# Experts fetched four slots by 32 tokens, their values added through 32-column matrices, and the mixers rewritten

## The chip, the cores and the metric

One core of one Trainium2 chip runs the whole program; the other cores are idle. The time is device microseconds of one execution, and the median of three runs of the kernel before is 1766.53 us (1764.23 to 1768.35). Everything is float32.

## The reference, cut to what matters

The program is a trunk of two layers over 256 tokens of 1024 channels. Each layer is a mixer and a channel mixer, each behind an RMS norm whose result is scaled and shifted by vectors that a product with `ada_w` gives (the modulation, 6 x 1024 columns a layer). Layer 0's mixer is attention with 8 heads beside a pooling mixer; layer 1's is a gated convolution of width 3. The channel mixer chooses, for every token and each of 8 heads, 16 of 16,384 experts by two top-16 searches over 128 keys, and then computes

```
expert = e1 * PEER_N_KEYS + e2
g = jax.nn.softmax(vs, axis=-1)
act = jax.nn.gelu(jnp.einsum('td,thkd->thk', xc, u_tab[expert]), approximate=False)
return jnp.einsum('thk,thkd->td', (g * act).astype(xc.dtype), v_tab[expert])
```

So each token needs 128 rows of `u` and 128 of `v`, 4 KB each. That is 256 x 2 x 128 rows of 8 KB, or 536.9 MB.

## The kernel before

The tokens are worked in two chunks of 128 (a token on each partition); a chunk of a layer is a visit, v = 0 to 3. The host joins each expert's `u` and `v` into a row of 8 KB. One slot (the same place in the expert list of all 128 tokens) is fetched by one indirect DMA of 128 rows, 1 MB, into one of nine places of `ring`. POOL issues these 512 gathers in order (line 465), each as soon as the values of the gather nine before are added (`summed`).

The slots go in pairs. DVE multiplies each of the two fetched `u` halves with the token's `h2` and sums (L1057), ACT takes the gelu of the two sums (L817), and DVE multiplies with the gates (L1043) and lays each factor on the diagonal of a 128x128 matrix (L1048). PE then multiplies the diagonal with the `v` half, two products of 512 columns a slot, into the banks `acc` (L644). All other work is cut into named stages, and one list, `order`, sets the order of every engine: the stages are woven between the pairs by the numbers of `COST`. DVE and ACT handle each pair of slots ahead of the stages that PE handles before it (`order_ahead`).

Weights come through SP's queue in pieces of 1 MB, 512 columns of half the rows (L419), so each partition gets four runs of 2 KB. Five places (`wring`) hold them, and the nine of `ring` too until gathers need them. PE's products with them are L484 (input, output and query), L507 (modulation, four products of 32 columns side by side) and L517 (spreading its row over partitions). A query is computed with tokens on partitions, transposed (L492) and multiplied with the keys (L629). Routing a head on DVE is `route` three times, `pick` and `gate` (lines 992 to 1037). Ahead of the first gather stand the modulation of layer 0, both norms, the input product of chunk 0, its attention, its output product, and the routing of two heads.

## Time and profile before

| what | value |
|---|---|
| median of the three runs | 1766.53 us |
| the profiled execution, its span | 1764.2 us |
| PE, DVE, ACT, POOL busy | 1435.3, 1181.2, 225.3, 567.5 us |
| DMA moved | 671.48 MB, 381 GB/s over the span |
| gathers' queue, weights' queue | 75.5% and 20.3% of 16 engines' span |

The profiled execution is one program run, and its span is the time from its first to its last instruction. Shares of engines are busy time over the span. A queue's share is the time that its packets took on the 16 DMA engines. A stretch of the span (a window) has its own busy times, which is where a bound is read.

### The profile page before, as it was taken

How to read it: one execution, taken by the hardware profiler on the slowest of the kernel's cores; microseconds unless marked ns; L12 is line 12 of the kernel's file. 1: busy time of each engine (PE TensorE's matmuls, PEld its weight loads, DVE VectorE, ACT ScalarE, POOL GpSimd, SP SyncE). 2: the span in 40 equal slices, each digit the busy share in tenths (PEclk: the TensorE clock that was granted, in tenths of full speed). 3: DMA queues.
4: the chain of work that ended last, by engine and by line, in shares of the span. 5: the costliest groups of instructions: out<-in, count | busy, mean ns of one | idle time of the engine just before them, and what ended most of it. 6: DMA issues, size and time to landing. Idle time of an engine off the chain costs nothing.

```text
span 1764.2 us, 12481 instructions
## 1 busy us (share of the span) xinstructions
PE 1435.3 (81%) x3640; PEld 610.3 (35%) x3640; DVE 1181.2 (67%) x3204; ACT 225.3 (13%) x537; POOL 567.5 (32%) x516
## 2 busy tenths in 40 slices
PE   5988898888887776988896779989888776777776
PEld 1433353433332222433342234344333332222222
DVE  2336956799998445446658853659999975666665
ACT  0211140122111000000001100001111200000000
POOL 0001333433333122323333323333333344444442
PEclk8999899999999888999999889999999889999999
DMA  9987989899998999999999889999998989999996
GB/s 363 377 321 263 388 325 367 354 400 394 411 409 305 406 405 408 413 410 413 413 413 418 338 335 411 411 403 399 342 381 333 354 339 422 422 421 421 421 422 274
DMA packets 141064, 671.48 MB, mean 381 GB/s; under 512 B 10668, under 2 KB 11436, under 8 KB 75460
## 3 DMA queue, kind: packets, MB, share of 16 engines
q0 software_dynamic: 73728, 536.90, 75.5%
q1 hardware_dynamic: 66980, 132.73, 20.3%
q10 hardware_dynamic: 288, 1.05, 0.2%
q8 instruction: 29, 0.48, 0.1%
q14 instruction: 39, 0.32, 0.0%
HBM read 669.60 MB, written 1.05 MB: 380 GB/s over the span
## 4 chain that ended last, share of the span: by engine, by line
PE 38%; DVE 28%; DMA 25%; issue 8%; SPq 1%; ACT 1%; POOL 0%; POOLq 0%; DVEq 0%; ACTq 0%
PE p_acc L644 20%; DMA t_ring<-in_uv,t_ids 17%; PE p_g L484 13%; DVE t_ring L1057 7%; DMA t_wring<-in_ada_w 4%; DVE t_diag L1048 3%; DMA t_wring<-in_conv_w_in 3%; DVE t_hm L994 2%; PE p_g L507 2%; PE p_t L492 1%; DVE t_i L993 1%; DMA t_ring<-in_ada_w 1%; DVE t_hm L1020 1%; DVE t_hm L1023 1%; DVE t_sub L1025 1%
## 5 line engine op out<-in xcount | busy, mean ns | idle before, releaser
L644 PE MATMUL p_acc<-t_ring,t_diag 128*128 128x512 f32 x2048 | 994.8, 634 | 239.0 <-DVE t_diag L1048 238.9
L465 POOL DMA_INDIRECT t_ring<-in_uv,t_ids x512 | 567.3, 1108 | 1173.6 <-PE p_acc L644 990.6
L1057 DVE CUSTOM_DVE_ANT_0 t_ring<-t_ring,t_h 128x1024 f32<-128x1024 f32 x512 | 616.4, 1224 | 289.9 <-DMA t_ring<-in_uv,t_ids 286.0
L644 PEld LDWEIGHTS p_acc<-t_ring,t_diag 128*128 128x128 f32 x2048 | 401.3, 202 | 805.4 <-issue 462.8
L484 PE MATMUL p_g<-t_wring,t_hT 128*128 128x512 f32 x480 | 217.2, 597 | 8.3 <-DMA t_wring<-in_conv_w_in 7.5
L817 ACT ACTIVATE t_gel<-t_dots 128x2 f32<-128x2 f32 x256 | 51.9, 203 | 1238.7 <-DVE t_dots L1057 1238.7
L1048 DVE TENSOR_SCALAR t_diag<-t_ident,t_coef 128x128 f32<-128x128 f32 x512 | 123.8, 284 | 21.3 <-PE p_acc L644 12.4
L484 PEld LDWEIGHTS p_g<-t_wring,t_hT 128*128 128x128 f32 x480 | 91.2, 191 | 124.0 <-issue 112.9
L871 DVE SCALAR_TENSOR_TENSOR t_modsum<-t_adab,t_ident,p_g 128x512 f32<-128x512 f32 x24 | 17.9, 747 | 109.8 <-PE p_g L507 109.7
L507 PE MATMUL p_g<-t_wring,t_silu 128*32 128x512 f32 x304 | 46.5, 720 | 40.6 <-DMA t_wring<-in_ada_w 40.5
L484 PE MATMUL p_g<-t_ring,t_hT 128*128 128x512 f32 x96 | 46.1, 641 | 1.4 <-ACT t_hT L700 1.4
L817 ACT ACT_TABLE_LOAD x34 | 43.6, 1283 | 0.6
L1043 DVE TENSOR_TENSOR t_coef<-t_gel,t_gates 128x2 f32<-128x2 f32 x256 | 40.0, 156 | 5.2 <-ACT t_gel L817 5.2
L484 PE MATMUL p_g<-t_wring,t_hm 128*128 128x512 f32 x96 | 42.9, 593 | 0.7 <-issue 0.7
L1057 DVE DVE_READ_ACCUMULATOR2_ANT t_dots<- 128x1 f32 x512 | 42.2, 82 | 0.0
L812 ACT ACT_TABLE_LOAD x30 | 38.5, 1283 | 0.5
L992 DVE MAX8 t_v<-t_work 128x8 f32<-128x128 f32 x64 | 18.6, 290 | 24.3 <-ACT t_work L805 23.3
L507 PEld LDWEIGHTS p_g<-t_wring,t_silu 128*32 128x32 f32 x304 | 7.9, 117 | 69.2 <-DMA t_wring<-in_ada_w 37.1
L629 PE MATMUL p_s<-t_keyT,t_work 128*128 128x128 f32 x128 | 18.3, 286 | 14.6 <-ACT t_work L797 14.6
L484 PEld LDWEIGHTS p_g<-t_ring,t_hT 128*128 128x128 f32 x96 | 19.6, 207 | 26.2 <-issue 24.0
L517 PE MATMUL p_g<-t_modsum,t_ones 128*128 128x512 f32 x48 | 27.0, 657 | 0.0
L986 DVE TENSOR_TENSOR t_work<-p_g,t_mod 128x512 f32<-128x512 f32 x8 | 5.5, 689 | 31.4 <-PE p_g L484 31.4
(123 smaller groups left out, 672.2 us busy)
## 6 DMA issues: line engine op xcount, KB each, us to landing
t_wring<-in_ada_w SPq DMA_DIRECT2D x38, 1024.0 KB, 16.1
t_wring<-in_conv_w_in SPq DMA_DIRECT2D x24, 1024.0 KB, 32.5
t_wring<-in_peer_w_q SPq DMA_DIRECT2D x22, 1024.0 KB, 16.3
t_ring<-in_ada_w SPq DMA_DIRECT2D x10, 1024.0 KB, 14.2
t_ring<-in_uv,t_ids POOLq DMA_INDIRECT x512, 10.6
t_wring<-in_conv_w_out SPq DMA_DIRECT2D x8, 1024.0 KB, 33.5
t_ring<-in_ab_w_in SPq DMA_DIRECT2D x6, 1024.0 KB, 14.3
t_wring<-in_ab_w_in SPq DMA_DIRECT2D x4, 1024.0 KB, 12.3
```

The source lines that it names most:

```text
L465: nc.gpsimd.indirect_dma_start(out=ring[:, n % RING, :], out_offset=None, in_=a[f"uv{layer}"], in_offset=bass.IndirectOffsetOnAxis(ap=ids[ ...
L484: last = nc.tensor.matmul(bank[:, :], lhsT[:, kk, :], weights_at(n)[:, k, :], start=kk == 0, stop=kk == KC - 1)
L507: last = nc.tensor.matmul(bank[32 * q:32 * q + 32, :], silu32[:, k, :], weights_at(n)[:, q, :], start=half == 0, stop=half == 1, tile_posi ...
L517: nc.tensor.matmul(bank[:, :], ones[:, 0:1].to_broadcast([P, P]), modsum[:, i % 2, :], start=True, stop=True).then_inc(mod_done, 1)
L644: last = nc.tensor.matmul(acc[half][:, :], diag[:, n % 2, s, :], ring[:, j % RING, D + half * NT:D + (half + 1) * NT], start=g == 0 and s ...
L812: nc.scalar.activation(gat, gat, ACT.Exp).then_inc(gexp, 1)
L817: nc.scalar.activation(gel[:, n % 2, :], dots[:, n % 2, :], ACT.Gelu).then_inc(gelued, 1)
L992: link(nc.vector.max(best[:, 0:8], values))
L994: link(nc.vector.match_replace(spare, best[:, 0:8], values, LOWEST))
L1043: link(nc.vector.tensor_tensor(coef[:, n % 2, :], gel[:, n % 2, :], gates[:, v % 2, g * GS:(g + 1) * GS], ALU.mult))
L1048: last = nc.vector.tensor_scalar(diag[:, n % 2, s, :], ident[:, :], coef[:, n % 2, s:s + 1], None, ALU.mult)
L1057: last = nc.vector.tensor_tensor_reduce(out=ring[:, j % RING, 0:D], in0=ring[:, j % RING, 0:D], in1=h2[:, v % CHUNKS, :], scale=1.0, scala ...
```

## The change

- A gather now fetches four slots of 32 tokens: partition 32s + i holds slot s of token i of a block of 32. Four gathers cover four slots of the chunk, as before; their count (512) and size (1 MB) stay.
- DVE's dot product reads `hrep`, in which each block of 32 tokens stands four times (PE products with the identity, stage `hrep`). The gates and expert numbers of a head are brought to the new partitions by 16 small products (stage `relay`) and two ACT copies; POOL spreads the gates over a 32x32 identity (`wg`).
- The factors are no longer laid out by DVE: ACT scales two 128x32 pieces of `wg` by the gelu (`wt`). PE multiplies each with the `v` half; the two slots and two halves of a pair go to four different column groups.
- The ring has eight places, freed by pairs; the weights' ring three, and weights never use the gathers' ring. The host lays every weight piece out so that a partition reads one run of 8 KB. POOL zeroes the gathers' ring first, and SP's constants for attention wait for that.
- The input product of layer 0 runs for both chunks before attention. Norms scale on ACT, and shift and scale are applied while copying the transposed chunk. The convolution and the query are computed with channels on partitions. Stages are placed by `lane` in stretches of pairs.
- Code for a dense part of the experts is there, with `DENSE = 0` it does nothing.

```diff
-SPARE_GROUPS = 3
-RING = 9
-WR = 5
+DENSE = 0
+RING = 8
+LEAD = RING // GS
+WR = 3
...
+    for layer in range(LAYERS):
+        va, vb, g0 = CHUNKS * layer, CHUNKS * layer + 1, GG * CHUNKS * layer
...
+        lane(lookups(va, range(2, PH)), g0 + 2, g0 + 2 + HG * (PH - 2))
+        lane(lookups(vb, range(PH)), g0 + 20, g0 + 50)
...
+            lane(mods(layer + 1, (0, 1)), g0 + 50, g0 + 64)
+            lane(mods(layer + 1, (2, 3, 4)), g0 + 64, end)
...
+    order = mods(0, (0, 1)) + normed(0, 0) + normed(1, 0) + [("in", 0), ("in", 1), ("qknorm", 0), ("in", 2), ("in", 3)]
+    order += [("qkT", 0, i) for i in range(2)] + [("pool", 0), ("poolout", 0), ("qknorm", 1)]
+    order += between(attention(0), mods(0, (2, 3, 4)), 2) + [("qkT", 1, i) for i in range(2)]
+    order += projection(0) + [("pool", 1), ("poolout", 1)]
+    order += normed(0, 1) + queries(0, [0]) + between(routing(0, [0]), queries(0, [1]) + replicas(0), 1)
+    order += [("wg", 0, 0)] + routing(0, [1])
...
+            nc.gpsimd.memset(ring[:, :, :], 0.0).then_inc(rows_zeroed, 1)
...
+                if n < LEAD:
+                    wait_full(pool, "poolout", 1)
+                    wait_full(pool, "qkT", 1, 1)
+                else:
+                    wait_summed(pool, n - LEAD)
...
+                for half in range(2):
+                    bank = bank_of("acc", v, half)
+                    for s in range(GS):
+                        u = GS * n + s
+                        b = (u + 2 * half) % QUAD
+                        last = nc.tensor.matmul(bank[BLK * b:BLK * b + BLK, :], wt[:, n % 2, s, :],
+                                                ring[:, u % RING, D + half * NT:D + (half + 1) * NT],
...
-                for s in range(GS):
-                    last = nc.vector.tensor_scalar(diag[:, n % 2, s, :], ident[:, :], coef[:, n % 2, s:s + 1],
-                                                   None, ALU.mult)
-                last.then_inc(diag_ready, 1)
...
+                nc.scalar.activation(gel[:, n % 2, :], dots[:, n % 2, :], ACT.Gelu).then_inc(gelued, 1)
+                if n >= 2:
+                    wait_summed(act, n - 2)
+                act.wait_ge(gelued, n + 1)
+                for s in range(GS):
+                    u = GS * g + s
+                    last = nc.scalar.activation(wt[:, n % 2, s, :], wg[:, (PH * v + u // PK) % 2, u % PK, :], ACT.Copy,
+                                                scale=gel[:, n % 2, s:s + 1])
+                last.then_inc(weighed, 1)
```

The first place is the head of SP's queue. Before, it reads (`in_ada_w` are modulation weights, `in_ab_w_in` those of the input product; `t_wring` and `t_ring` the two rings):

```order
L410 DMA t_cols<-in_cols 128x44
L419 DMA t_wring<-in_ada_w 128x4x512 x2
L424 DMA t_ident<-in_ident 128x128
L426 DMA t_adab<-in_ada_b 24x512 [waits s_zeroed]
L419 DMA t_wring<-in_ada_w 128x4x512 x3
L419 DMA t_ring<-in_ada_w 128x4x512
L432 DMA t_mod<-in_norm_mix_g 128x1024
L432 DMA t_mod<-in_norm_ffn_g 128x1024
L433 DMA t_x<-in_x 128x2x1024
L419 DMA t_ring<-in_ada_w 128x4x512 x2
L419 DMA t_ring<-in_ab_w_in 128x4x512 x6
```

and after:

```order
L490 DMA t_wring<-in_ada 128x2048
L497 DMA t_x<-in_x 128x2x1024
L490 DMA t_wring<-in_ada 128x2048
L500 DMA t_ring<-in_poolm 128x1536 [waits s_rows_zeroed]
L501 DMA t_ring<-in_pool_w 128x512
L502 DMA t_cells<-in_bias 128x384
L503 DMA t_keyT<-in_keyT 128x512
L504 DMA t_iota<-in_iota 128x128
L505 DMA t_ident<-in_ident 128x32
L490 DMA t_wring<-in_ada 128x2048 [waits s_part_used]
L490 DMA t_wring<-in_ada 128x2048 [waits s_full2]
```

Fourteen pieces stood there without waiting for a product; now three do, and the fourth stands behind a wait for the zeroing and six constants, and then each behind the product three pieces earlier.

The second place is DVE in the stretch of gathers alone. A pair before (`s_row_in4` and the like say that a gather has landed; the second row of each dot product reads its sum out):

```order
L1057 ISA t_ring,t_dots<-t_ring,t_h 128x1024 [waits s_row_in4]
L1057 ISA t_dots 128x1
L1057 ISA t_ring,t_dots<-t_ring,t_h 128x1024 [waits s_row_in5]
L1057 ISA t_dots 128x1
L1043 TENSOR_TENSOR t_coef<-t_gel,t_gates 128x2 [waits s_gelued]
L1048 TENSOR_SCALAR t_diag<-t_ident,t_coef 128x128 [waits s_summed,s_chain]
L1048 TENSOR_SCALAR t_diag<-t_ident,t_coef 128x128
```

and after, one pair and the half of the next:

```order
L1297 ISA t_ring,t_dots<-t_ring,t_hrep 128x1024 [waits s_row_in4,s_weighed]
L1297 ISA t_dots 128x1
L1297 ISA t_ring,t_dots<-t_ring,t_hrep 128x1024 [waits s_row_in5]
L1297 ISA t_dots 128x1
L1297 ISA t_ring,t_dots<-t_ring,t_hrep 128x1024 [waits s_row_in6,s_weighed]
```

The coefficient and the two diagonals have left DVE; its first dot product of a pair now waits for ACT's scaling of the pair two before.

## Rows read from the trace of the kernel before

**Rows 1.** The page: span, busy times, GB/s in 40 slices, the two large queues.

```profile
span 1764.2 us, 12481 instructions
...
PE 1435.3 (81%) x3640; PEld 610.3 (35%) x3640; DVE 1181.2 (67%) x3204; ACT 225.3 (13%) x537; POOL 567.5 (32%) x516
...
GB/s 363 377 321 263 388 325 367 354 400 394 411 409 305 406 405 408 413 410 413 413 413 418 338 335 411 411 403 399 342 381 333 354 339 422 422 421 421 421 422 274
...
q0 software_dynamic: 73728, 536.90, 75.5%
q1 hardware_dynamic: 66980, 132.73, 20.3%
```

**Rows 2.** Busy time of each engine by stretch (the first line names the columns).

```profile
core 0: us, PE busy (x) PEld busy (x) DVE busy (x) ACT busy (x) POOL busy (x), PEclk, DMA share, GB/s
160.00:1751.00 1591.00, 1296.85 (x3141) 552.77 (x3140) 1114.39 (x3009) 198.69 (x469) 562.45 (x507) 0.94 0.98 389
1239.00:1425.00 186.00, 151.48 (x347) 66.15 (x346) 176.67 (x545) 40.42 (x72) 65.01 (x61) 0.92 0.91 349
1425.00:1720.00 295.00, 219.86 (x474) 86.10 (x473) 181.33 (x419) 11.99 (x59) 124.25 (x119) 0.99 1.01 415
```

**Rows 3.** The page's costliest groups: line, engine, tiles, count | busy, mean ns | idle.

```profile
L644 PE MATMUL p_acc<-t_ring,t_diag 128*128 128x512 f32 x2048 | 994.8, 634 | 239.0 <-DVE t_diag L1048 238.9
...
L1057 DVE CUSTOM_DVE_ANT_0 t_ring<-t_ring,t_h 128x1024 f32<-128x1024 f32 x512 | 616.4, 1224 | 289.9 <-DMA t_ring<-in_uv,t_ids 286.0
...
L1048 DVE TENSOR_SCALAR t_diag<-t_ident,t_coef 128x128 f32<-128x128 f32 x512 | 123.8, 284 | 21.3 <-PE p_acc L644 12.4
...
L1043 DVE TENSOR_TENSOR t_coef<-t_gel,t_gates 128x2 f32<-128x2 f32 x256 | 40.0, 156 | 5.2 <-ACT t_gel L817 5.2
```

**Rows 4.** DMA issues: count, KB, median us to landing; last line, the gathers.

```profile
t_wring<-in_ada_w SPq DMA_DIRECT2D x38, 1024.0 KB, 16.1
...
t_ring<-in_peer_w_q SPq DMA_DIRECT2D x2, 1024.0 KB, 9.0
...
DMA to landing us min/median/max: 5.3/10.6/18.0
```

**Rows 5.** Timeline of PE up to the first gather: start, us, instruction.

```profile
6.46 1.94 PE L507 MATMUL p_g<-t_wring,t_silu 128*32 128x512 f32 x8 [6.46 <-DMA t_wring<-in_ada_w]
...
44.44 16.01 PE L484 MATMUL p_g<-t_ring,t_hT 128*128 128x512 f32 x32 [0.69 <-ACT t_hT L700]
...
81.95 1.04 PE L507 MATMUL p_g<-t_ring,t_silu 128*32 128x512 f32 x8
...
102.74 13.97 PE L484 MATMUL p_g<-t_ring,t_hm 128*128 128x512 f32 x32 [0.20 <-DVE t_mod L884]
...
137.47 1.16 PE L629 MATMUL p_s<-t_keyT,t_work 128*128 128x128 f32 x8 [0.69 <-ACT t_work L797]
```

**Rows 6.** ACT groups by shape: copies out of the transpose bank.

```profile
L700 ACT ACTIVATE t_hT<-p_t 128x512 f32<-128x512 f32 x16 | 8.9, 594 | 59.6 <-PE p_t L492 59.6
...
L743 ACT ACTIVATE t_keep<-p_t,t_cols 128x128 f32<-128x128 f32 x8 | 2.3, 402 | 0.0
```

**Rows 7.** Memset groups of DVE, then of POOL, by shape.

```profile
L836 DVE MEMSET t_adab<- 128x512 f32 x1 | 0.5, 485 | 0.9 <-PEq L1132 0.9
...
L837 DVE MEMSET t_ones<- 128x1 f32 x1 | 0.1, 59 | 0.0
...
L1132 POOL MEMSET const-float32-1.0<- 128x1 f32 x1 | 0.1, 105 | 0.0
```

**Rows 8.** Timeline of DVE: head two of routing, the first dot product, the last.

```profile
149.52 0.30 DVE L992 MAX8 t_v<-t_work 128x8 f32<-128x128 f32 x1
...
159.73 1.23 DVE L1057 CUSTOM_DVE_ANT_0 t_ring<-t_ring,t_h 128x1024 f32<-128x1024 f32 x1
...
1751.13 1.23 DVE L1057 CUSTOM_DVE_ANT_0 t_ring<-t_ring,t_h 128x1024 f32<-128x1024 f32 x1 [1.22 <-DMA t_ring<-in_uv,t_ids]
```

**Rows 9.** Timeline of POOL: the first gather.

```profile
149.09 1.08 POOL L465 DMA_INDIRECT t_ring<-in_uv,t_ids  x1 [148.64 <-DVE t_ids L1026]
```

More of the change, by code:

```diff
@@ new lines, in normed, with attention, projection @@
+    def normed(v, which):
+        return [("norm", v, which), ("normT", v, which, 0), ("normT", v, which, 1)]
+    def attention(c):
+        steps = []
+        for i in range(HEADS + 2):
+            steps += [("score", c, i)] if i < HEADS else []
+            steps += [("probT", c, i - 1)] if 0 <= i - 1 < HEADS else []
+            steps += [("value", c, i - 2)] if i >= 2 else []
+        return steps + [("attout", c), ("attT", c)]
+    def projection(v):
+        steps = [("out", v, i) for i in range(OUT_TILES)]
+        return steps + [("outread", v, i) for i in range(OUT_TILES)]
@@ new lines, in convolution, with queries, routing, lookups @@
+    def convolution(v):
+        return [s for f in range(CONV_PAIRS) for s in (("conv", v, f), ("convread", v, f))]
+    def queries(v, heads):
+        return [s for h in heads for s in (("query", v, h), ("key", v, h))]
+    def routing(v, heads):
+        steps = []
+        for h in heads:
+            steps += [("route", v, h, k) for k in range(3)] + [("pick", v, h), ("relay", v, h)]
+        return steps
+    def lookups(v, heads):
+        heads = list(heads)
+        steps = queries(v, heads[:1])
+        for n, h in enumerate(heads):
+            steps += between(routing(v, [h]), queries(v, heads[n + 1:n + 2]), 1)
+        return steps
@@ new lines, in trunk @@
+    place, filled_n = {}, [0] * 8
+    for stage in order:
+        for b, key in fills(stage):
+            place[key] = (b, filled_n[b])
+            filled_n[b] += 1
+    entry, source = {}, []
+    for name, *w in order:
+        if name in ("modpart", "in", "out"):
+            keys = [(name, *w, half) for half in range(2)]
+        elif name == "conv":
+            keys = [(name, *w, part) for part in range(3)]
+        elif name in ("query", "act", "val"):
+            keys = [(name, *w)]
+        else:
+            continue
+        for key in keys:
+            entry[key] = len(source)
+            source.append(key)
@@ L248, in trunk @@
+    part_nth = {}
+    for key in source:
+        if key[0] in ("modpart", "in", "out", "conv") and key[-1] == 0:
+            part_nth[key] = len(part_nth)
     ctx = ExitStack()
@@ new lines, in bank_of, with full_of, free_of, closes @@
+        def bank_of(*key):
+            return banks[place[key][0]]
+        def full_of(*key):
+            return full[place[key][0]]
+        def free_of(*key):
+            return free[place[key][0]]
+        def closes(n):
+            v, g = divmod(n, GG)
+            return g == GG - 1 and not values_last(v)
+        def wait_summed(engine, n):
+            if closes(n):
+                wait_full(engine, "acc", n // GG, 1)
+            else:
+                engine.wait_ge(summed, n + 1 - sum(closes(m) for m in range(GG - 1, n, GG)))
@@ new lines, in mod_ @@
+                last.then_inc(free_of("mod", layer, i), 1)
+            def norm(v, which):
+                n = nth["norm", v, which]
+                if n == 0:
+                    dve.wait_ge(x_in, 16)
+                before = [s for s in nth if s[0] == "norm" and nth[s] == n - 1]
+                if before:
+                    wait_full(dve, "normT", *before[0][1:], 1)
+                src = x[:, v % CHUNKS, :]
+                link(nc.vector.tensor_tensor_reduce(out=hm[:, :], in0=src, in1=src, scale=1.0, scalar=0.0,
```

1628 lines of the change are left out of this document (914 added, 714 removed).

## The prediction

> **What bounds the kernel now.** I read the page first, then the stretches, then three timelines. On the page the reader is to see that no engine is full (PE 81%, DVE 67%) while the two large DMA queues together took 95.8% of the 16 engines' time: 75.5% for 536.90 MB of gathers, 20.3% for 132.73 MB of weights and constants [rows 1]. Where nothing but gathers runs, the last 40ths of the span show 421 to 422 GB/s, so one gather of 1.0486 MB takes 2.49 us there. The queues also give a price per byte: 1764.2 x 0.755 / 536.90 = 2.48 us per MB for gathers (8 KB rows), 1764.2 x 0.203 / 132.73 = 2.70 us per MB for weights (2 KB rows), 8.8% more; a 1 MB weight piece is so put at 2.49 x 1.088 = 2.71 us.
>
> The span falls into three. Before the first dot product at 159.7 [rows 8] DMA is often idle behind a serial chain (the first gather is issued at 149.1 [rows 9]). From 160 to 1751 it moves 389 GB/s [rows 2]. From the last landing to the end it is 13 us [rows 8]. For the middle: 512 gathers x 2.49 = 1275 us; of the 122 weight pieces (ten rows of the view from x38 to x2 [rows 4]) 40 belong to stages ordered ahead of the first gather, 82 x 2.71 = 222. Together 1497 of 1591 us, so 94 us are lost to something other than bytes. The stretches say to what: from 1239 to 1425, where heads are routed, DVE is busy 176.7 of 186 us and DMA falls to 349 GB/s, a loss of 186 x (1 - 349/415) = 30 us; from 1425 to 1720, with PE busy 220 of 295 us and DVE 181, DMA runs at 415 [rows 2].
>
> **The value matrices.** Now each pair of gathers costs PE 8 records (a float32 product is two) of a 128-column matrix, 994.8 us in all, or 3.9 a pair, and DVE two 128x128 diagonals and a coefficient, 123.8 + 40.0 = 164 us [rows 3]. After, a pair is four products of 32 columns in four different column groups. The same form stands in the modulation stage: four such products, eight records, took 1.04 us in a busy PE and 1.94 as the first work of the execution [rows 5]. So PE falls to 0.27 to 0.50 ms for all values, whichever holds. DVE loses its 164 us outright; ACT gets two 128x32 scalings a pair, which I put at the 128x512 copy's 0.59 us at most [rows 6], 1.2 of the 5 us that DMA needs for a pair. PE is no bound any more and I take no time for it in the middle.
>
> **DVE in the routed stretches.** One head of routing takes from 149.52 to 159.73, 10.2 us [rows 8]; a pair of dot products 2 x 1.20 plus the hand-over, 2.5 [rows 3]. The edit drops one small reduce and adds one small product per head, nothing on balance. In the order of after, groups 20 to 50 of each layer hold 30 pairs and 11 to 12 heads: 75 + 121 = 196 us of DVE in layer 0 against (60 gathers + 16 pieces) x 2.49 = 189 of DMA, and 195 against 180 in layer 1. DVE stays the bound there, but by 7 + 15, about 20 us in all.
>
> **Weights.** After there are 128 pieces, 34 ahead of the first gather and three prefetched: 91 in the middle. Each is one row of 8 KB a partition, as in a gather. The nearest row is the gather's price, 2.49 (227 us); the other bound is 2.71 (247), which I keep for the range. The Trainium skill, "DMA: Bandwidth & Descriptors", section "Why small descriptors are slow (HBM only)", puts a fixed overhead of some three cycles on a packet. By it, 67/64 against 259/256 would make the 2 KB rows 3.5% dearer, the two queues' rows say 8.8%; by the page the weights would save 8 us in the middle where I count 20, and the total would be 12 us higher.
>
> **The middle after.** 1275 + 227 = 1502 at full rate. I take 415 GB/s and not 421 for the small waits that a mixed stretch keeps [rows 2]: + 22. DVE + 20. Twelve pieces of the modulation of layer 1 stand within two groups; PE and DVE wait for them while the eight ring slots fill, + 5 for refilling (one landing of 5.3 us [rows 4]). Sum 1549; before 1591. Gain 42.
>
> **The start after.** Here the change loses. Four things: (a) SP's queue holds six constants and every piece after the third behind the zeroing of the ring by POOL, 16,384 columns. DVE's memset takes (485 - 59) / 511 = 0.83 ns a column [rows 7], so 14 us; POOL's one-column memset is 1.8 times DVE's, so up to 25. I take 14, as it is the same one write a column. The Trainium skill, "GPSIMD Engine Reference", section "3.1 Elementwise — side-by-side cycle accounting", gives 1.03 cycles an element for such loops, an estimate of 14.1 us by its clock; no run here shows it yet. The 1.5 MB of constants then land by 21 and pieces four to eight by 34: the first four modulation tiles end at 38, and both chunks are transposed and scaled (sixteen ACT copies at 0.40 [rows 6], one dot-like sum and ten small DVE steps each) by 49. (b) The input product now runs for both chunks: 64 products instead of 32. Sixteen took 16.01 us cold and 13.97 warm [rows 5], 0.87 each warm: 56 + 2 = 58, to 107. (c) Attention with six modulation tiles: the tiles' 12 pieces have three slots instead of fourteen. Three are there at 107 or soon after; the fourth can only be issued when PE has used the first, at about 116, lands 5.3 later, and eight more follow at 2.5: 141. The rest of attention and the second chunk's transposes: 146. (d) Output product 14 [rows 5], two reads, norm, transposes: 170. The transposed query is 16 products of 128 columns at 0.25 to 0.29 (four with eight records took 1.16 [rows 5]), 4 us, then keys and copies: 175. One head: 186. New behind it, and on the path: 16 relay products, two copies, and the POOL product that stands ahead of the gathers in its queue; I put these at 6 together, between 3 (the column-group rows) and 10. First gather 192, first landing 197, first dot product 198: 38 us later than before. Bounds: 185 (no slow edges, half of the relay) to 210 (memset at 25 us, cold PE).
>
> **The end.** Dots, gelu and scaling, two products, two or three reads, one store: about the same 13 us: the last pair's 3.9 us of products shrinks to 1 to 2, one store of 512 KB takes the place of smaller ones. 0, between -4 and +3.
>
> **Sum** of the profiled execution: 198 + 1549 + 13 = 1760, against 1764.2. The median of the runs shown is 1766.5, 2.3 above that span, so I forecast **1762 us**. About 3.5 us (0.2%) is what a measurement of this kernel tells from no change; the forecast lies just beyond it.
>
> **Rivals.**
> First, slower by the start: with a ring of three pieces and in-order engines, the phases (a) to (d) add up worse than by hand. For it: the third and fourth 40ths already fall to 321 and 263 GB/s before, and every microsecond of a later first gather is a microsecond of the result, since the middle is bound by bytes. Against it: the product times are read off rows. It decides from a first gather after 200, where the sum passes 1770; at 210 it is 1780.
> Second, DVE's relief is not had in the routed stretches: DVE now waits inside a head for ACT's exponential (whose table alternates with gelu's), and for the convolution's products, before its next dot products. Then the middle keeps before's 94 us of loss: 1502 + 94 = 1596, a time of about 1809. Against it: three microseconds of DVE work cover that wait, and convolution steps of 48 products (12 us, or 22 by the slow one of the two rates) are no longer than the ring and its pieces, 8 x 2.49 + 3 x 2.49 = 27 us.
> Third, the middle reaches the bytes: PE's backlog was what held DMA at 415, and DVE's heads are smoothed by the ring: 198 + 1502 + 12 + 13 and the 2.3: 1727, and some 1733 with a few waits.
> Fourth, the weights' rows bring nothing: + 20, to 1782.
>
> **How the numbers follow.** Forecast as reckoned, 1745 to 1778: 0.48. Late start, about 1785: 0.20. DVE or waits, about 1805: 0.10. Bytes alone, about 1730: 0.16. Weights no cheaper, about 1780: 0.06. Of the forecast's 0.48 a bit over half lies below 1763, 0.12 within. That gives faster 0.45, same 0.14, slower 0.41. The range that leaves out 0.1 at either side is 1725 to 1805.
>
> **What would show it.** The first gather by POOL at 192 (185 to 210), the memset at 14 us. PE busy near 0.9 ms instead of 1.4, with four records of the value product starting together. DVE near 1.07 ms. The middle from the first dot product to the last landing at 1549 with GB/s near 410, dips only in the two routed stretches with DVE above 95%. The weights' queue at 2.5 us per MB. It is wrong if the first gather comes after 200, or if the middle still runs under 395 GB/s.

## The result and the profile after

The changed kernel takes 1793.56 us (median of four runs, 1790.74 to 1803.77) where the kernel before takes 1767.44 (1764.23 to 1769.44): ratio 1.0159, with a 95% interval of 1.0128 to 1.0189. It is 1.6% slower. The forecast was 1762 us and faster; its range of 1725 to 1805 holds the time, its direction was wrong. The forecast's chances of faster and slower, 0.45 and 0.41, were nearly even.

The page of the changed kernel, with the lines that answer to [rows 1]:

```profile
span 1802.0 us, 19883 instructions
...
PE 1048.4 (58%) x7176; PEld 518.3 (29%) x7176; DVE 1035.6 (57%) x2450; ACT 409.6 (23%) x1259; POOL 627.1 (35%) x549
...
GB/s 317 70 183 216 140 384 418 421 421 390 418 385 352 421 405 316 402 421 421 422 422 420 421 421 415 420 413 397 409 421 324 343 420 422 421 421 422 421 422 312
...
q0 software_dynamic: 73728, 536.90, 72.3%
q1 hardware_dynamic: 20180, 138.07, 19.4%
```

The reader is to see three things. DVE lost 146 us of busy time, and the weights' queue went from 2.70 to 1802.0 x 0.194 / 138.07 = 2.53 us per MB, both near the forecast. PE lost 387 us and ends at 1048, where 0.9 ms was forecast. And the first five 40ths, 225 us, read 317, 70, 183, 216 and 140 GB/s where before they read 363, 377, 321, 263 and 388: the start is long and moves little.

Values on PE, from the groups of the page, answer to [rows 3]: 224.8 + 183.8 = 408.6 us where 994.8 stood. So PE's other work grew, from 440 to 640 us.

```profile
L1297 DVE CUSTOM_DVE_ANT_0 t_ring<-t_ring,t_hrep 128x1024 f32<-128x1024 f32 x512 | 628.3, 1242 | 476.5 <-DMA t_ring<-in_uv,t_ids 470.0
L816 PE MATMUL p_b<-t_ring,t_wt 128*32 128x512 f32 x1024 | 224.8, 971 | 358.7 <-ACT t_wt L1061 358.6
L816 PE MATMUL p_a<-t_ring,t_wt 128*32 128x512 f32 x1024 | 183.8, 801 | 197.8 <-ACT t_wt L1061 197.5
```

PE's timeline at the start (start, us, instruction, what ended the idle time before it). The rows are the first modulation product, two of one column (the partial sums and the bias), the input product, the first work of attention, the output product and the query:

```profile
15.02 3.64 PE L596 MATMUL p_b<-t_wring,t_silu 128*32 128x512 f32 x16 [15.02 <-DVE t_silu L1103]
...
25.52 0.59 PE L614 MATMUL p_b<-t_ones,t_modsum 128*128 128x1 f32 x2
26.04 0.58 PE L616 MATMUL p_b<-t_ident,t_adab 24*128 24x1 f32 x2
...
62.66 6.27 PE L648 MATMUL p_a<-t_wring,t_hT 128*128 128x512 f32 x8 [2.53 <-ACT t_hT L943]
...
120.27 1.04 PE L659 MATMUL p_t<-t_ident,t_ring 128*128 128x128 f32 x8
...
180.04 15.85 PE L732 MATMUL p_a<-t_wring,t_cells 128*128 128x512 f32 x32
...
206.29 6.18 PE L765 MATMUL p_t<-t_hT,t_wring 128*128 128x128 f32 x32 [2.27 <-ACT t_hT L943]
```

POOL's timeline then has the first gather, which answers to [rows 9], at 226.50:

```profile
0.74 13.75 POOL L517 MEMSET t_ring<- 128x16384 f32 x1 [0.29 <-POOLq L1421]
...
225.29 1.05 POOL L556 TENSOR_TENSOR t_wg<-t_ident,t_gs 128x512 f32<-128x512 f32 x1 [210.80 <-ACT t_gs L1039]
226.50 1.12 POOL L535 DMA_INDIRECT t_ring<-in_uv,t_ids  x1 [0.17 <-issue]
```

The last dot product starts at 1791.27, 10.7 us ahead of the end (13 before). The stretch between:

```profile
232.00:1789.00 1557.00, 859.80 (x6224) 412.67 (x6228) 972.08 (x2269) 362.58 (x1138) 607.87 (x539) 0.67 0.99 406
```

(PE, weight load, DVE, ACT and POOL busy, granted clock, DMA share, GB/s.) From the first dot product, at 234.6, to the last it is 1556.7 us, where 1591.4 stood [rows 8] and 1549 was forecast.

### The profile page after: what moved, and what is told of

It is laid out like the page before. It is cut to its first block, busy times and chain, and to the rows that moved or that the text cites. A ratio compares the mean times of both kernels' runs of the same rounds, so it can differ in the third digit from the quotient of the medians.

```text
span 1802.0 us, 19883 instructions
## 1 busy us (share of the span) xinstructions
PE 1048.4 (58%) x7176; PEld 518.3 (29%) x7176; DVE 1035.6 (57%) x2450; ACT 409.6 (23%) x1259; POOL 627.1 (35%) x549
## 3 DMA queue, kind: packets, MB, share of 16 engines
q1 hardware_dynamic: 20180, 138.07, 19.4%
HBM read 673.88 MB, written 1.05 MB: 375 GB/s over the span
## 4 chain that ended last, share of the span: by engine, by line
DMA 40%; PE 24%; DVE 21%; issue 6%; POOL 5%; ACT 3%; SPq 0%; ACTq 0%; POOLq 0%; DVEq 0%
DMA t_ring<-in_uv,t_ids 36%; DVE t_ring L1297 8%; POOL t_ring L535 4%; PE p_b L816 3%; DMA t_wring<-in_ada 3%; PE p_t L765 3%; PE p_a L816 2%; PE p_a L751 2%; PE p_a L648 2%; PE p_b L648 2%; PE p_a L732 1%; ACT t_wt L1061 1%; PE p_b L596 1%; DVE t_cand L1239 1%; PE p_b L751 1%
## 5 line engine op out<-in xcount | busy, mean ns | idle before, releaser
L1297 DVE CUSTOM_DVE_ANT_0 t_ring<-t_ring,t_hrep 128x1024 f32<-128x1024 f32 x512 | 628.3, 1242 | 476.5 <-DMA t_ring<-in_uv,t_ids 470.0
L816 PE MATMUL p_b<-t_ring,t_wt 128*32 128x512 f32 x1024 | 224.8, 971 | 358.7 <-ACT t_wt L1061 358.6
L816 PE MATMUL p_a<-t_ring,t_wt 128*32 128x512 f32 x1024 | 183.8, 801 | 197.8 <-ACT t_wt L1061 197.5
L765 PE MATMUL p_t<-t_hT,t_wring 128*128 128x128 f32 x1024 | 147.1, 312 | 10.7 <-DMA t_wring<-in_w_q 6.4
L765 PEld LDWEIGHTS p_t<-t_hT,t_wring 128*128 128x128 f32 x1024 | 142.2, 226 | 38.0 <-issue 28.6
L1061 ACT ACTIVATE t_wt<-t_wg,t_gel 128x32 f32<-128x32 f32 x512 | 136.6, 314 | 25.0 <-PE p_b L816 0.9
L751 PEld LDWEIGHTS p_a<-t_hT,t_wring 128*128 128x128 f32 x384 | 47.8, 209 | 7.1 <-issue 7.1
L751 PE MATMUL p_a<-t_hT,t_wring 128*128 128x128 f32 x384 | 48.6, 293 | 1.3 <-issue 1.3
L751 PEld LDWEIGHTS p_b<-t_hT,t_wring 128*128 128x128 f32 x384 | 45.9, 201 | 6.5 <-issue 6.4
L751 PE MATMUL p_b<-t_hT,t_wring 128*128 128x128 f32 x384 | 46.9, 286 | 1.2 <-DMA t_wring<-in_w_conv 1.2
```

Of the source, the lines that this page charges most:

```text
L751: last = nc.tensor.matmul(bank[:, at_:at_ + P], w[:, j, k, :], hT[:, k, c * P:(c + 1) * P], start=k == 0, stop=k == KC - 1)
L765: last = nc.tensor.matmul(bank[:, s * P:(s + 1) * P], w[:, s, k, :], hT[:, k, c * P:(c + 1) * P], start=k == 0, stop=k == KC - 1)
L816: last = nc.tensor.matmul(bank[BLK * b:BLK * b + BLK, :], wt[:, n % 2, s, :], ring[:, u % RING, D + half * NT:D + (half + 1) * NT], start= ...
L1061: last = nc.scalar.activation(wt[:, n % 2, s, :], wg[:, (PH * v + u // PK) % 2, u % PK, :], ACT.Copy, scale=gel[:, n % 2, s:s + 1])
L1297: last = nc.vector.tensor_tensor_reduce(out=ring[:, u % RING, 0:D], in0=ring[:, u % RING, 0:D], in1=hrep[:, v % CHUNKS, u % QUAD, :], scal ...
```

## The experiments

Two times are read in each trace: when POOL issues the first gather (the start), and how long it takes from there to the 512th (the middle). Before: 149.1 and 1591.3. After: 226.5 and 1550.6. So the change loses 77 us at the start and gains 41 in the middle. (The profiled execution of after is the longest of its four, 1803.8 us; in a second profile of it, below, at 1796.6 us, the first gather stands at 221.1, with a middle of 1548.8. Each middle here is read from one execution, so differences of 1 to 2 us mean nothing.) Each kernel was timed beside the kernel before; that one's medians were 1766.7 to 1769.1 in the jobs. The theory at the outset: the start is a serial chain on PE, each microsecond of it counts, and two causes stretch it, the memset and the small products of the modulation. The rivals: three places for weight pieces, or losses in the middle. A and B below are the theories of each expectation.

**The memset reduced** to one column of each place.

```diff
-            nc.gpsimd.memset(ring[:, :, :], 0.0).then_inc(rows_zeroed, 1)
+            nc.gpsimd.memset(ring[:, :, 0:1], 0.0).then_inc(rows_zeroed, 1)
```

> The changed kernel, but POOL zeroes one column of each ring place instead of all 16,384 columns. Theory A (the start is one serial chain, the middle is bound by bytes, so what the start gives back the time gives back): DVE's first step on the silu vector, which took 11.58 us and ended with the memset, takes 0.2 us; PE's first product starts near 7 instead of 15.0, the first gather near 217 instead of 226.5, the time falls by 8 to 12 us, to about 1784. Rival B (the start waits for weight pieces, of which only three fit): the first gather moves by less than 4 us and the time by less than 4.

Measured: 1794.67 us, ratio 1.0157 (1.0136 to 1.0177), no change against 1.0159. PE began at 6.38 instead of 15.02, but then waited for pieces, 2.07, 3.17 and 4.37 us, and the input product began at 61.0 where 62.7 to 65.4 is what traces with the memset and the same products show. The first gather came at 217.0, where A had put it, but traces with the memset have it at 218 to 228, so this says little, and the middle is 1549.1. The memset had its length and its blocking, but what stood behind it was mostly hidden by the landing of pieces: 2 to 4 us at the input product, not 8 to 12, and nothing in the time.

**The bias back on DVE**: the partial sums are read by DVE, which adds the bias, instead of by ACT; the products of L610 and L616 go.

```diff
-                        nc.tensor.matmul(bank[:, j:j + 1], modsum[:, i % 2, j * P:(j + 1) * P], ones[:, 0:1],
-                                         start=True, stop=False)
-                        last = nc.tensor.matmul(bank[:, j:j + 1], adab[0:MOD_ROWS, j * P:(j + 1) * P],
-                                                ident[0:MOD_ROWS, n:n + 1], start=False, stop=True)
+                        last = nc.tensor.matmul(bank[:, j:j + 1], modsum[:, i % 2, j * P:(j + 1) * P], ones[:, 0:1],
+                                                start=True, stop=True)
...
+                nc.vector.scalar_tensor_tensor(out=modsum[:, i % 2, :], in0=adab[:, :], scalar=ident[:, n:n + 1],
+                                               in1=bank_of("modpart", layer, i)[:, :], op0=ALU.mult, op1=ALU.add)\
```

> The changed kernel, but the modulation's bias is added by DVE when it reads the product out of PSUM, as before the change, instead of by a second set of products in PE. A: a column tile takes 2.1 us of PE instead of 4.2 and a row tile 2.0 instead of 4.1, ten tiles stand ahead of the first gather: first gather about 20 us earlier (near 206), time down by 18 to 24, to about 1772. B (the tiles wait for their weight pieces, at 2.5 us a piece): the attention stretch, 59.7 us, shrinks only to what 12 pieces need, the first gather moves by 5 to 8 us, time down by 5 to 8.

Measured: 1788.31 us, ratio 1.0118 (1.0099 to 1.0137). By the median the rival seems to have it. The two times of its trace say otherwise: first gather at 201.2, input product from 56.5, attention 43.0 us instead of 52 to 60; and a middle of 1555.4, 5 to 7 longer. The start gained about what the first theory said (20 us against 221.1), and part of it was lost later. The profiled execution, 1784.1 us, is the shortest of the four; the three others, 1788 to 1789, may have started later.

**The pieces of layer 1's modulation spread** over pairs 66 to 92, where twelve stood in two pairs.

```diff
-            lane(mods(layer + 1, (2, 3, 4)), g0 + 64, end)
+            lane(mods(layer + 1, (2, 3, 4)), g0 + 66, g0 + 92)
```

> The changed kernel, but the six modulation tiles of layer 1 that stood within two pairs (64 and 65) are spread over pairs 66 to 92. A: the stretch from 640 to 715, now at 348 GB/s with POOL waiting 29 and 25 us at a time, runs at 421; that is 75 x (1 - 348/421) = 13 us, so time down by 10 to 14. Rival C (DMA loads these pieces at any place, and the ring refills at once): within 3 us of no change.

Measured: 1778.02 us, ratio 1.0067 (1.0043 to 1.0090), 15.5 us less than after; the middle 1532.1 instead of 1550.6. The stretch 640 to 715 of after, and then of this kernel:

```profile
640.00:715.00 75.00, 50.86 (x212) 18.95 (x208) 20.07 (x43) 9.49 (x24) 13.86 (x13) 0.57 0.87 348
```

```profile
640.00:715.00 75.00, 45.26 (x244) 20.28 (x240) 33.55 (x60) 14.00 (x46) 25.43 (x23) 0.73 1.01 421
```

In after, POOL waits twice in it for the same line, the values, which PE has behind the modulation's products (between 644.5 and 701.2 PE does eight records of values, and waits 6.1, 2.1 and 4.8 us for pieces):

```profile
676.70 0.94 POOL L535 DMA_INDIRECT t_ring<-in_uv,t_ids  x1 [28.97 <-PE p_b L816]
...
703.43 1.17 POOL L535 DMA_INDIRECT t_ring<-in_uv,t_ids  x1 [24.55 <-PE p_b L816]
```

**Chunk 1's input product cut**: 24 of its 32 products are left out, so its output is not the reference's.

```diff
-                        for k in range(KC // 2):
+                        for k in range(KC // 2 if c == 0 else 1):
```

> The changed kernel, but of chunk 1's 32 input products in layer 0 only 8 are made (two of eight channel blocks a tile), so 24 x 0.86 = 20.6 us of PE are left out; queries, keys and values of chunk 1 are therefore not the reference's. A: first gather 20 us earlier and time down by 19 to 22, to about 1773: the start counts one for one. Rival D (the middle has slack of its own, set by DVE's and PE's order and not by bytes): the middle lengthens, time down by 10 or less.

Measured: 1773.51 us, ratio 1.0037 (1.0022 to 1.0053), 20 less. The input product takes 36.8 us instead of 57.6, the first gather comes at 196.2, and the middle is 1548.6, as in after: a start that is shorter by the input product alone is a result that is shorter by as much. (Against 221.1 the first gather is 25 us earlier; what is beyond the 20.8 lies in attention, 52.3 us against 54.6, and in the scatter that the next run shows.)

**The changed kernel once more**, without an edit.

> The changed kernel itself, a second time, to see which part of its first gather's time is its own and which belongs to one execution. Its profiled execution was at 1803.8 us, the others at 1790.7 to 1795.7; its first gather was issued at 226.5, and in the kernel whose only edit lies behind the first gather (spread pieces) at 218.2, with the attention stage (start of the output product less end of the input product) at 51.7 instead of 59.8 us and the granted clock of 100:150 at 0.97 instead of 0.83. Theory P (the stage is bound by TensorE, and the clock it is granted differs from execution to execution): a profiled execution with another granted clock in 100:200 and a first gather that moves with it, between 216 and 227, the rest of the span within 3 us of 1575 (the span less the first gather's time). Rival Q (the stage waits for weight pieces, and the executions differ in DMA): the first gather moves while TensorE's products keep their durations. Median 1790 to 1796 by both.

Measured: 1795.15 us, ratio 1.0145 (1.0123 to 1.0167). First gather at 221.1, middle 1548.8. The stretch 100:150 and the whole of attention (to the output product), of after, then of this execution; last, attention in the trace of the spread pieces, whose instructions are the same up to there:

```profile
100.00:150.00 50.00, 46.03 (x160) 18.96 (x162) 5.07 (x26) 12.15 (x36) 0.00 (x0) 0.83 0.58 210
120.27:180.04 59.77, 53.94 (x245) 30.14 (x244) 4.98 (x30) 15.50 (x50) 0.00 (x0) 0.66 0.61 229
```

```profile
100.00:150.00 50.00, 45.92 (x176) 19.89 (x174) 6.55 (x33) 12.99 (x38) 0.00 (x0) 0.90 0.60 214
121.43:176.02 54.59, 48.64 (x246) 27.56 (x245) 4.98 (x30) 15.61 (x50) 0.00 (x0) 0.74 0.68 250
```

```profile
122.21:173.87 51.66, 45.82 (x246) 27.44 (x244) 4.99 (x30) 15.51 (x50) 0.00 (x0) 0.78 0.70 265
```

PE is busy 92% of 100:150 in both, with more instructions done at a granted clock of 0.90 than at 0.83. Attention is the same work in all three, 245 or 246 records, and took 59.8 us at a granted clock of 0.66, 54.6 at 0.74 and 51.7 at 0.78; what is longer is PE's busy time. Traces of kernels whose instructions are the same up to the first gather have it between 218 and 228, and the clock of this stage accounts for most of it: theory P. What makes the clock differ between executions of one program is not shown.

**Three edits together**: memset, bias (layer 0 only), spread.

```diff
             def modpart(layer, i):
 
+                if layer == 1:
+                    return
                 wait_full(dve, "modpart", layer, i)
```

> Three edits together: the ring's memset is one column a place, the modulation bias of layer 0 is added by DVE while it reads the partial sums (layer 1's stays with TensorE), and the pieces of layer 1's modulation are spread over 26 pairs. Theory A (start and middle add up): the bias alone brought the first gather to 201.2, where 218 is the usual one, and its middle was 5.5 us longer, which I put to DVE doing the bias in layer 1 between dot products; the spread alone made the stretch from the first gather to the last dot product 1546 instead of 1565; the memset is worth 2. So first gather 199, last dot product 1546 later, 12.7 for the end and around the span: 1758, clearly faster than the kernel before (1767.5). Rival B (what the start gains, the middle gives back, because an earlier first gather meets a longer queue of products and stages): the same first gather, a middle of 1552 to 1556 and 1764 to 1768, no gain on the kernel before.

Measured: 1771.32 us, ratio 1.0017 (1.0004 to 1.0029): 3 us above rival B's 1764 to 1768 and far from A's 1758. First gather at 198.5, middle 1542.0 where spreading alone had 1532.1; 8.5 of the 9.9 us between them arise between the gathers 48 and 144. DVE's waits in 335:592 name the place (total, times, longest), and its timeline shows one:

```profile
DVE t_modsum L1136 <- issue: 4.6, 1, 4.6
DVE t_modsum L1136 <- PE p_s L598: 4.3, 1, 4.3
```

```profile
402.84 0.75 DVE L1136 SCALAR_TENSOR_TENSOR t_modsum<-t_adab,t_ident,p_s 128x512 f32<-128x512 f32 x1 [4.58 <-issue]
403.50 1.22 DVE L1318 CUSTOM_DVE_ANT_0 t_ring<-t_ring,t_hrep 128x1024 f32<-128x1024 f32 x1
```

Two modulation tiles of layer 0 stand in the routed stretch. Their bias on DVE costs 0.75 us of work and 4.3 to 4.6 of waiting each, ahead of a dot product whose gather had landed. (The profile names PE for one of the waits and no releaser, `issue`, for the other; the code has the same wait for PE's partial sums at both.)

**The same, with DVE's bias only in the ten tiles ahead of the first gather.**

```diff
-                if layer == 1:
+                if layer == 1 or i >= 10:
                     return
```

> As the three edits together, but DVE adds the bias only in the ten modulation tiles that stand ahead of the first gather; the two of layer 0 that stand in the routed stretch (pairs 30 to 46) and all of layer 1 keep TensorE's products. In the trace of the three edits DVE stood 8.9 us at two of these additions, between 335 and 592, waiting for TensorE's partial sums, and the gathers 48 to 120 took 245.6 us instead of 237.3. Theory A (an addition of DVE that waits for TensorE costs what it waits, where DVE is the bound, and this is where the gain of the start went): first gather 198.5, last dot product 1547 later, about 1760, 9 to 11 less than the three edits. Rival B (an earlier first gather is paid back anyway): 1771 again.

Measured: 1763.09 us, ratio 0.9977 (0.9967 to 0.9987), 8 less; middle 1535.8. Its profiled execution had a late start (204.9). Most of the payback was that wait; 3.7 of the 9.9 us in the middle remain, and no cause is shown for them.

**Routing of the second chunk over 42 pairs** instead of 30, on top of it.

```diff
-        lane(lookups(vb, range(PH)), g0 + 20, g0 + 50)
+        lane(lookups(vb, range(PH)), g0 + 20, g0 + 62)
```

> As the one before, and with the routing of the second chunk's heads laid over pairs 20 to 62 of each layer instead of 20 to 50. Between pairs 20 and 50 stood 11 to 12 heads of 10.2 us beside 30 pairs of 2.5 us, 195 us of DVE for 189 of DMA; over 42 pairs it is 9.5 heads in the 30, 172 us. Theory A (DVE is the bound in the two routed stretches, at 93% busy and 355 to 380 GB/s): the 60ths of lost rate come back, 10 to 20 us in two layers, 1740 to 1750. Rival B (what DVE does not spend there it spends between pairs 50 and 62, next to the copies of the next visit and pieces of modulation): within 4 us of the kernel without this edit.

Measured: 1745.77 us, ratio 0.9880 (0.9866 to 0.9894), 17 less again; middle 1516.6. The two routed stretches by gathers 0 to 120 and 264 to 384: 367.4 and 390.5 us instead of 377.0 and 398.4.

**A fourth place for weight pieces**, in the changed kernel and in the fastest one (the room comes from tiles that nothing uses).

```diff
-WR = 3
+WR = 4
```

> The changed kernel with four places for weight pieces instead of three; the room comes from tiles that nothing uses, and nothing else changes. Before the first gather TensorE waits for a piece twice, 2.35 and 2.30 us; the rest of that stretch is its own products and waits for ACT and DVE. Theory A (the products are the bound): first gather 3 to 5 us earlier, the usual 218 to 226 less that, which one profile can't tell; the burst of twelve pieces in the middle is met by one more piece ahead, 2 to 3 us less; 1784 to 1790. Rival B (three places bound the attention stage, as the prediction had it, at 2.5 us a piece after each use): 10 us or more in the start, the product of the attention stage back to back with full rate, 1780 or less. Rival C (nothing moves): 1794.

> The fastest version so far (memset, bias ahead of the first gather, spread pieces, routing over 42 pairs), with four places for weight pieces. Its TensorE waits for pieces nine times before the first gather: 6.4 for the first, which stays, and 15.6 us in eight others, of which the 3.2, 4.4 and 2.6 us ones stand on the chain. Theory A (here the places count, since the products that covered the landings are gone): first gather 5 to 10 us earlier than 201, 1736 to 1741. Rival B (the time of landing counts, not the place: the pieces queue behind the constants): within 3 us of 1746.

Measured: 1783.84 us, ratio 1.0078 (1.0045 to 1.0110), and 1733.41 us, ratio 0.9799 (0.9777 to 0.9822). In the changed kernel the middle is 7 to 9 us shorter, most of it where the twelve pieces stand (gathers 120 to 144: 111.3 us instead of 118); the first gather, at 216.2, is hardly outside the scatter. In the fastest the first gather comes 9.1 us earlier and the middle is as it was. Attention went there from 47.1 to 37.6 us, but 6.7 of these 9.5 us are PE's own busy time, at a granted clock of 0.94 instead of 0.78, and only the rest is waiting. Whether the fourth place brought the clock or the execution did, one trace of each can't tell; the medians of four executions each, 12.4 us apart with no overlap, say that the time is the place's. So at the start three places were hardly a bound while PE's products covered the landings, and cost something when these were gone.

**The kernel before with weight pieces in runs of 8 KB, and the changed kernel with 2 KB** (the edit is that of the first).

```diff
-                    sp.dma_start(weights_at(n), rows.rearrange("(k p) n -> p k n", p=P)).then_inc(w_in[place[n]], 16)
+                    sp.dma_start(weights_at(n).rearrange("p k n -> p (k n)"), w[i, half]).then_inc(w_in[place[n]], 16)
```

> The kernel before with one edit: the host lays each weight piece out so that a partition reads one run of 8 KB instead of four of 2 KB. The prediction priced a 1 MB piece at 2.71 us before and 2.49 after, 8.8% apart by the shares of the queues. Theory A (the price by the queues' rows counts where the stretch is bound by bytes): of the 82 pieces behind the first gather most stand in stretches at or near full rate, so up to 82 x 0.22 = 18 us less: 1749 to 1756, and the weights' queue near 2.5 us per MB. Rival B (3.5% by the overhead of a packet): 8 us less, 1759. Rival C (the routed stretches and the start, not bytes, set the time): within 3 us of before.

> The changed kernel with each weight piece back in four runs of 2 KB a partition instead of one of 8 KB. In the kernel before the same edit the other way made no difference (0.9992), although the weights' queue fell from 20.3% to 18.5% of the span. Theory A (in the changed kernel bytes are the bound in most of the middle, at 421 GB/s, so here the price of a piece counts): 91 pieces x 0.22 to 0.24 = 20 to 22 us more, 1814. Rival B (a packet's overhead of the weights lies beside other packets, as in the kernel before): within 4 us of 1794.

Measured: 1766.63 us, ratio 0.9992 (0.9980 to 1.0005), and 1828.70 us, ratio 1.0342 (1.0318 to 1.0365). Lines of the first, then of the second:

```profile
q1 hardware_dynamic: 20132, 132.73, 18.5%
```

```profile
q1 hardware_dynamic: 69332, 138.07, 20.7%
...
t_wring<-in_w_q SPq DMA_DIRECT2D x32, 1024.0 KB, 16.1
```

The queue's price moves as forecast in both, 2.46 and 2.74 us per MB. In the kernel before it buys nothing. In the changed one 2 KB rows cost 34 us, more than the 20 to 22 by price that were expected: the median landing of a query piece is 16.1 us instead of 9.9, and with three places PE meets pieces that are not there. The landing times are read; that they make up the other 12 to 14 us is argued. The Trainium skill, "DMA: Bandwidth & Descriptors", "Why small descriptors are slow (HBM only)", puts a fixed cost on each packet, 3.5% between 2 and 8 KB by the estimate in the prediction; the shares of both pairs of kernels say 8 to 10%, and the measurement decides.

**DVE given back its work**: two 128x128 scalings and a small product a pair.

```diff
+                for s in range(GS):
+                    link(nc.vector.tensor_scalar(pad[:, :], ident[:, :], ident[:, s:s + 1], None, ALU.mult))
+                link(nc.vector.tensor_tensor(pad[:, 0:GS], ident[:, 0:GS], ident[:, 0:GS], ALU.mult))
```

> The changed kernel with DVE given back what the change took from it: two 128x128 scalings by a column and a 128x2 product behind each pair's dot products, with results that nothing reads, 0.28 x 2 + 0.16 us, 184 us over 256 pairs. Theory A (DVE is the bound only in the two routed stretches, and the relief there is what the change gains in the middle): 60 pairs stand there, 60 x 0.72 = 43 us later, and elsewhere the work is hidden: 1835. Rival B (DVE has slack everywhere, since the gathers set the pace): within 5 us of 1793. Rival C (DVE's time counts also beyond those stretches): more than 60 us, over 1853.

Measured: 1839.33 us, ratio 1.0397 (1.0376 to 1.0417), 45 more; the middle is 1589.9, 39 to 41 more and within 2 us of the kernel before's (the first gather, at 228.4, is a late one). The routed stretches (gathers 0 to 120, 264 to 384) of after, then of this kernel:

```profile
234.00:601.00 367.00, 223.97 (x1908) 122.23 (x1908) 280.49 (x766) 126.91 (x345) 138.33 (x123) 0.73 0.98 404
1060.00:1461.00 401.00, 248.48 (x2160) 154.93 (x2160) 300.45 (x798) 108.50 (x324) 141.97 (x127) 0.77 0.97 395
```

```profile
234.00:620.00 386.00, 223.59 (x1908) 123.35 (x1908) 322.76 (x940) 127.04 (x345) 137.61 (x124) 0.72 0.95 385
1080.00:1502.00 422.00, 251.19 (x2160) 156.97 (x2160) 343.99 (x979) 108.67 (x324) 140.03 (x128) 0.75 0.93 376
```

They are 17 and 21 us longer; the rest of the middle agrees within 2 us. Over the whole stretch DVE is busy only 76% and 75% in after; the loss of rate is in parts of it, of which two in after are:

```profile
500.00:560.00 60.00, 24.19 (x264) 10.07 (x268) 56.67 (x166) 19.15 (x55) 17.31 (x17) 0.60 0.88 355
1340.00:1400.00 60.00, 28.43 (x237) 13.42 (x236) 56.67 (x170) 17.46 (x51) 18.53 (x18) 0.67 0.87 346
```

DVE is busy 94% there. The kernel before passes the same gathers in its stretches

```profile
159.00:524.00 365.00, 316.02 (x801) 143.32 (x799) 298.85 (x886) 77.56 (x161) 127.84 (x116) 0.95 0.96 381
1020.00:1419.00 399.00, 340.35 (x808) 150.79 (x808) 308.05 (x875) 59.06 (x123) 135.37 (x122) 0.94 0.95 372
```

in nearly the time of after (764 us against 768), but at 381 and 372 GB/s instead of 404 and 395: the changed kernel moves 19 MB more in them (307 for 288), the gathers being the same, which is 46 us at 421 GB/s. So both ways of reading put the relief at 40 to 46 us.

**TensorE given back some of its work**: from the third pair of a visit on, each pair's products are preceded by four with zeros.

```diff
+                            nc.tensor.matmul(bank_of("acc", v, half)[BLK * b:BLK * b + BLK, :], zt[:, :],
+                                             ring[:, u % RING, D + half * NT:D + (half + 1) * NT],
+                                             start=False, stop=False, tile_position=(0, BLK * b))
```

> The changed kernel with TensorE given back part of what the change took from it: each pair's four products of 32 columns are preceded by four more with a matrix of zeros, 1.6 us a pair, 400 us in all, so that the values cost TensorE 0.8 ms instead of 0.4 (0.99 before). Theory A (TensorE's share is hidden behind the gathers, and its 0.58 ms less are worth nothing by themselves): within 5 us of 1794. Rival B (a place of the ring comes free 1.6 us later, and the stages that stand between the pairs come later too): 15 us or more, 1810 and above. Rival C (a busier TensorE is granted the higher clock more often and its stages end sooner): 5 us or more less.

Measured: 1800.80 us, ratio 1.0188 (1.0173 to 1.0202), 6 more, between A and B; the middle 1562.9, 12 to 14 longer, in an execution of 1808.4 us where the three others took 1800 to 1802. The stretch of the middle, cut as in after:

```profile
232.00:1789.00 1557.00, 1047.16 (x8148) 460.20 (x8144) 962.62 (x2252) 359.87 (x1129) 602.83 (x535) 0.80 0.98 403
```

It got twice the value products for 187 us more of PE's time, not 409; beside it the granted clock rose from 0.67 to 0.80. So the value of PE's relief, as far as this gives it back, is small but not zero: 6 us by the medians, up to 14 by this execution.

## Why the prediction was wrong, point by point

The sum was 198 + 1549 + 13. The last two came as 1556.7 and 10.7. **The failed step is "The start after"**: the first dot product at 198, measured 234.6. Against the kernel before the first dot product came 75 us later where 38 were forecast, and the stretch from it to the last was 35 us shorter where 42 were; so the time rose. By its terms, first gather included (the last column is the fastest version, the one with a fourth place):

| term | forecast | after | fastest |
|---|---|---|---|
| (a) to the input product | 49 | 62.7 | 51.5 |
| (b) input product | 58 | 57.6 | 57.9 |
| (c) attention, six tiles | 39 | 59.8 | 37.6 |
| (d) output product to query | 24 | 26.3 | 25.1 |
| query to first gather | 22 | 20.2 | 20.1 |
| first gather | 192 | 226.5 | 192.2 |

(a) The memset was sized rightly, 13.75 us for 14, but it was given the whole delay, and it was worth 2 to 4 (with the bias on DVE as well 2.5 to 6: the input product at 50.7 in the first run of three edits and 54.0 in the next, 56.5 with the bias alone). What was not sized is PE's part of a modulation tile: a column tile ends in eight one-column products of two records each, at 0.52 us a product (the rows at 25.52 and 26.04 above) or 0.31 where the clock was high, 2.7 to 4.1 us a tile, 15 us for the four tiles ahead of the input product. They end at 46.9, for 38. The code shows these products, and the forecast had no term for them. Without half of them, in the run with the bias on DVE, the input product started at 56.5. Also the transposes and scaling took 15.8 us for the 11 reckoned.

(c) was reckoned as bounded by three places for pieces, 2.5 us each, with PE's products taken for hidden. It was the other way round: PE was busy 90% of it (53.94 of 59.77 us) and waited 2.30 us once for a piece. The bias experiment takes 9 to 17 us out of this stage, by which execution it is held against. The fourth place alone gave at most a few (49.2 at a granted clock of 0.80). With both done the stage is 37.6, what had been forecast for it, but at a clock of 0.94. The clock is the third part: at 0.66 this stage is 8 us longer than at 0.78, and the forecast had a cold PE only in its bound of 210.

(b), (d) and the rest held within 2.5 us. The first rival was the mechanism as far as a late start goes, though not by its ring of three pieces, and its arithmetic holds: it put 1780 at a first gather at 210, which is 1791 to 1796 at 221 to 226, and 1794 was measured. It had 0.20, against 0.48 for the forecast, because the products' times had been "read off rows", while those of two forms (one column, and the bias) had not been multiplied out at all. The last column's first gather, 192.2, is the forecast's by luck: it took three edits to the start (memset, bias, fourth place) and a high clock to get there.

**The middle** had nearly the right sum with parts that offset, which is partly luck. The relief of DVE is real: giving it back costs 40 us, and all of it in the two routed stretches, as forecast. Weight rows of 8 KB, counted as 20 us, buy nothing in the kernel before; in the changed kernel they keep 34 us from being lost. The burst of twelve pieces was put at 5 us of refilling; spreading it gives 15.5 in the time and 17 to 19 in the middle. What failed in that term is that the pieces do not only stop the flow, they stand in PE's queue ahead of the values that free the ring, 28.97 and 24.55 us of waiting at POOL. The second rival (no relief) did not come, nor did the third. The fourth (weights no cheaper) holds for the kernel before and not for the changed one. What a ring of eight places instead of nine and the rewritten mixers are worth in the middle no run separates.

**The values** came as forecast, 0.41 ms (0.27 to 0.50): a pair's eight records, 0.80 to 0.97 us each in the groups above, take 1.93 us together where they stand alone, so about four run side by side. PE's sum did not: near 0.9 ms was forecast and 1.05 measured, since its other work was taken as unchanged at 0.44 ms and is 0.64, at a lower clock and with products that were new (all one-column products of the program take 66 us). That PE is no bound in the middle held nearly: doubling the value products cost 6 to 14 us.

## What to carry to other kernels

When a stage ahead of a pipelined stretch is serial, its length is the result: count every instruction of the in-order engine in it, with a row's price for each form, before asking what the transfers do; a product of one column still cost 0.3 to 0.5 us with its two records. DVE's relief was worth something here only in the stretches with parts where DVE is busy 94%, and there an operation that waits costs its wait and not its work. One trace of a serial start scatters: the same instructions took 218 to 228 us. A median hides a gain that is lost again elsewhere; the time of the nth gather in each trace shows where.

## What had not been expected of the hardware

POOL's memset held up DVE. In after the third instruction of DVE, 128x8 elements, lasts until the memset ends (0.74 + 13.75 = 14.49); with the short memset it took 0.17 us (the last row).

```profile
2.94 11.58 DVE L1099 TENSOR_SCALAR t_silu<-t_silu 128x8 f32<-128x8 f32 x1 [1.76 <-ACT t_silu L905]
14.55 0.20 DVE L1101 RECIPROCAL t_silu<-t_silu 128x8 f32<-128x8 f32 x1
```

```profile
2.79 0.17 DVE L1099 TENSOR_SCALAR t_silu<-t_silu 128x8 f32<-128x8 f32 x1 [1.62 <-ACT t_silu L905]
```

The Trainium skill, "SBUF — State Buffer", section "Who interferes with whom", says that a `tensor_scalar` can enter a mode that needs the port pair shared with GpSimd, and that whoever comes first holds it for a whole instruction while the other waits. The trace agrees, 11.58 us against 0.17. PE's first product starts at 15.02 for it, where [rows 5] have 6.46; that is worth the 2 to 4 us at the input product that the run with the short memset shows.

One program was granted different clocks in the same stage in different executions (0.66 and 0.74 over attention, with PE busy 90% and 89%), which moves the first gather by 5 us. And part of what PE was relieved of came back as a slower clock: in the stretch of gathers alone a pair's four products take 1.93 us (start, us, instruction) at a granted clock of 0.50, the lower of its two levels (1.2 GHz), where [rows 2] have 0.99 in 1425:1720. The stretch is a row of busy times, as above.

```profile
1703.37 1.93 PE L816 MATMUL p_b<-t_ring,t_wt 128*32 128x512 f32 x8 [3.01 <-ACT t_wt L1061]
```

```profile
1600.00:1764.00 164.00, 63.22 (x268) 6.62 (x264) 82.39 (x132) 24.31 (x99) 79.47 (x70) 0.50 1.01 421
```
